# A decoder layer on 8 cores: squares of the sub-layer output summed in pairs on VectorE, and a new order of parts

**Trace summary.** How to read it: one execution, slowest core, us unless ns; L and a number is a source line. 1 busy time by engine, 2 the same in 40 slices (tenths; PEclk the granted TensorE clock), 3 DMA queues, 4 the chain that set the end, 5 groups by cost and what they waited for, 6 DMA issues and landing times.

```text
span 2126.2 us, 41698 instructions; the slowest of 8 cores (2112.4 to 2126.2 us)
## 1 busy us (share of the span) xinstructions
PE 1895.9 (89%) x14744; PEld 1228.6 (58%) x14744; DVE 899.9 (42%) x2061; ACT 1023.0 (48%) x1935; POOL 221.0 (10%) x421
## 2 busy tenths in 40 slices
PE   6889898859989989988869999999999885999996
PEld 3455466645657756756656556656655654655663
DVE  2220457774352152156774342052116777345213
ACT  2232458775643231248886631251234888565122
POOL 1010011100021110001100001001010110000100
PEclk9999899979989989989979999999998997999998
DMA  9599547724399999656864545576553764424541
GB/s 182 95 171 159 85 78 135 128 55 80 73 176 168 171 177 181 109 90 112 143 116 70 126 74 100 90 149 112 97 102 55 128 116 80 79 41 80 100 70 68
DMA packets 78072, 234.91 MB, mean 110 GB/s; under 512 B 8080, under 2 KB 25360, under 8 KB 77456
## 3 DMA queue, kind: packets, MB, share of 16 engines
q0 software_dynamic: 60048, 208.53, 58.4%
q1 hardware_dynamic: 17824, 23.71, 3.9%
HBM read 428.78 MB, written 13.38 MB: 208 GB/s over the span
## 4 chain that ended last, share of the span: by engine, by line
PE 74%; DVE 10%; ACT 6%; DMA 5%; issue 4%; DVEq 0%; POOL 0%; ACTq 0%; SPq 0%; POOLq 0%
PE ps L554 60%; PE ps L723 5%; DMA ring<-wgu 3%; PE ps L576 2%; PE ps L660 1%; ACT L856 1%; PE ps L569 1%; DVE x_b L1128 1%; DVE yg_b L1126 1%; PE ps L637 1%; PE ps L648 1%; PE ps L563 1%; DMA ring<-taps 1%; DVE yg_a L1109 1%; DVE x_a L1128 1%
## 5 line engine op out<-in xcount | busy, mean ns | idle before, releaser
L554 PE MATMUL ps<-yg_a,ring 128*128 128x384 bf16 x2976 | 525.0, 334 | 19.7 <-DMA ring<-wgu 9.4
L554 PE MATMUL ps<-yg_b,ring 128*128 128x384 bf16 (+1 forms) x2976 | 458.1, 310 | 7.0 <-DVE Gp_a L1151 3.4
L554 PEld LDWEIGHTS ps<-yg_a,ring 128*128 128x128 bf16 x2976 | 295.4, 100 | 224.8 <-issue 46.8
L554 PEld LDWEIGHTS ps<-yg_b,ring 128*128 128x128 bf16 x2976 | 290.3, 98 | 151.4 <-issue 11.6
L856 ACT ACT_TABLE_LOAD x173 | 222.0, 1283 | 4.1 <-PEq L311 1.1
L554 PE MATMUL ps<-big_a,ring 128*128 128x384 bf16 x1248 | 214.6, 326 | 0.0
L554 PE MATMUL ps<-big_b,ring 128*128 128x384 bf16 (+2 forms) x1504 | 201.2, 286 | 4.9 <-DMA ring<-kTs 2.5
L1138 DVE TENSOR_TENSOR big_b<-Cp_b,ps 128x384 bf16<-128x384 f32 (+1 forms) x132 | 67.2, 509 | 291.6 <-PE ps L554 279.0
L908 ACT ACTIVATE Cp_a<-ps 128x384 f32<-128x384 f32 x132 | 64.7, 490 | 253.7 <-PE ps L554 243.8
L1138 DVE TENSOR_TENSOR big_a<-Cp_a,ps 128x384 bf16<-128x384 f32 x132 | 72.5, 553 | 250.7 <-PE ps L554 249.8
L554 PEld LDWEIGHTS ps<-big_b,ring 128*128 128x128 bf16 x1504 | 129.9, 98 | 67.1 <-issue 7.6
(11 more groups left out here) (263 smaller groups left out, 2443.7 us busy)
## 6 DMA issues: line engine op xcount, KB each, us to landing
ring<-wgu POOLq DMA_DIRECT2D x132, 512.0 KB, 10.5
ring<-wd POOLq DMA_DIRECT2D x66, 512.0 KB, 6.3
ring<-win POOLq DMA_DIRECT2D x48, 512.0 KB, 9.6
ring<-taps POOLq DMA_DIRECT2D x48, 512.0 KB, 7.9
ring<-wout POOLq DMA_DIRECT2D x24, 512.0 KB, 9.9
ring<-kTs POOLq DMA_DIRECT2D x16, 512.0 KB, 15.8
ring<-vs POOLq DMA_DIRECT2D x16, 512.0 KB, 15.4
ring<-taps POOLq DMA_DIRECT2D x24, 256.0 KB, 7.4
```

The source lines that it names most:

```text
L554: ins = pe.matmul(out, l, m, start=(k == 0), stop=(k == n - 1))
```

**Old kernel.**

| what | value |
|---|---|
| time, median of 3 runs | 2129.95 us (2126.34 to 2131.97) |
| the profiled execution | 2127.77 us, span of its slowest core 2126.2 us |
| span of the cores | 2112.4 to 2126.2 us |
| granted TensorE clock, mean of each core | 0.943 to 0.951 |
| TensorE matmul busy | 1895.9 us, 89% |
| ScalarE busy | 1023.0 us, 48% |
| VectorE busy | 899.9 us, 42% |
| GpSimd busy | 221.0 us, 10% |
| chain that ended last | PE 74%, DVE 10%, ACT 6%, DMA 5%, issue 4% |

**Reference program.**

```python
def rmsnorm(x, g):
    xf = x.astype(jnp.float32)
    y = xf * lax.rsqrt(jnp.mean(xf * xf, axis=-1, keepdims=True) + EPS)
    return (y * g.astype(jnp.float32)).astype(x.dtype)

def decoder_layer(x, conv4_buf, lru_h0, conv31_buf, mem_k, mem_v, p):
    x = x + FFN_RES * rmsnorm(swiglu(rmsnorm(x, p['g_ff1_pre']), ...), p['g_ff1_post'])
    mix, new_conv4, new_h, new_conv31 = token_mixer(rmsnorm(x, p['g_mix_pre']), ...)
    x = x + rmsnorm(mix, p['g_mix_post'])
    x = x + rmsnorm(memory_attention(rmsnorm(x, p['g_mem_pre']), mem_k, mem_v, ...), p['g_mem_post'])
    x = x + FFN_RES * rmsnorm(swiglu(rmsnorm(x, p['g_ff2_pre']), ...), p['g_ff2_post'])
    ...
```

**Modification.** VectorE adds the two bf16 squares of chunks 2k and 2k+1 into a buffer `Gp` that the mixer also uses, and TensorE sums the four pairs. ScalarE's square of chunk d (from d = 2 on) waits for the pair add that freed its buffer, no longer for a matmul; the pair add waits for the matmul that read the pair before last. The sum of a pair is issued after the next even chunk. All three order strings are new from the first turns on; only their beginnings are shown.

```diff
@@ TURNS (the first line of each string)
     "tensor": turns(
-        "a20b11abab4ab3mb3m12a3b4a4b2ababababababababab2a3ba5b8a3ba4b2aba3b2ab2a3b2ab2a3b2ab2a2bab2aba3b3ababab2ab2ab3a8ba2babab2ab2ab2abababab2aba2b"
+        "a20b11ababababababamb2m6babm2b4m2b2am2bababab2a2babababababa7bab8a3ba4b2aba3b2ab2a3b2ab2a3b2ab2a2bab2aba2bab2aba2bab2ab5a6ba3bab2ab2ab2abab2"
...
     "scalar": turns(
-        "a21b12abab4ab2m8bmb3m12a3b4a4b2abababababababababa3baba5b9a4b2ec2ac2babefc2ac3edabd3fcbac4deadbd2fdcbac4deadbd2fdcbcac3dbaded3fbc5a2d2bd3efb"
+        "a21b12abababababam8bamb2m6babm2b4m2b2am2bababab2a2babababababa8bab9a4b2ec2ac2babefc2ac3edabd3fcbac4deadbd2fdcbac4deadbd2fdcbcac3dbaded3fbc2a"
...
     "vector": turns(
-        "a20b11abab4ab3m8b3m12a3b4a4b4a8b8a8b8a2ea2b2e3c2a2fcb2e2f2ec2a2fce2dbdbdf2ecacac2fcde2db2df2ecacac2fcde2db2d2fdfecfca2c3db2de2d3f2ec5fa2d2b2"
+        "a20b11ababababababam8b2m6babm2b4m2b2am2bab2abababa9b9a8b8a2ea2b2e3c2a2fcb2e2f2ec2a2fce2dbdbdf2ecacac2fcde2db2df2ecacac2fcde2db2d2fdfecfca2c3"
...
+        def flat3(ap):
+            return ap.rearrange("p g j -> p (g j)")
@@ tensor_program
-            def postsum(si, tag, g, d):
+            def postsum(si, tag, g, k):
                 n = n_out(g.sid, si, tag)
-                pe.wait_ge(*act_norm("ysq", si, tag, g.sid, d))
-                pe.matmul(ps[g.stat][:, :n], ones[:, :], g.roll[:, d % 2, :n], start=(d == 0), stop=(d == 7)).then_inc(
-                    *pe_norm.up("ysum", si, tag, g.sid, d))
+                pe.wait_ge(*dve_norm("pair", si, tag, g.sid, k))
+                pe.matmul(ps[g.stat][:, :n], ones[:, :], flat3(g.Gp[k % 2][:])[:, :n], start=(k == 0), stop=(k == 3)).then_inc(
+                    *pe_norm.up("ysum", si, tag, g.sid, k))
@@ ffn, mixer and attention of tensor_program
-                    if d:
-                        postsum(si, tag, g, d - 1)
+                    if d and d % 2 == 0:
+                        postsum(si, tag, g, d // 2 - 1)
                 yield start(sid, si, tag, "ys", 0)
-                postsum(si, tag, g, 7)
+                postsum(si, tag, g, 3)
@@ post of scalar_program
                     if d >= 2:
-                        act.wait_ge(*pe_norm("ysum", si, tag, sid, d - 2))
+                        act.wait_ge(*dve_norm("pair", si, tag, sid, d // 2 - 1))
...
-                act.wait_ge(*pe_norm("ysum", si, tag, sid, 7))
+                act.wait_ge(*pe_norm("ysum", si, tag, sid, 3))
@@ post_add of vector_program
+                for k in range(4):
+                    yield end(sid, si, tag, {"f0": "dn", "f1": "dn", "mx": "out", "at": "wo"}[tag], 2 * k + 1) + 1.0
+                    dve.wait_ge(*act_norm("ysq", si, tag, sid, 2 * k + 1))
+                    if k >= 2:
+                        dve.wait_ge(*pe_norm("ysum", si, tag, sid, k - 2))
+                    dve.tensor_tensor(out=flat3(g.Gp[k % 2][:])[:, :n], in0=g.roll[:, 0, :n], in1=g.roll[:, 1, :n], op=ALU.add).then_inc(
+                        *dve_norm.up("pair", si, tag, sid, k))
```

More of the change, by code:

```diff
@@ L44 @@
     "tensor": turns(
-        "a20b11abab4ab3mb3m12a3b4a4b2ababababababababab2a3ba5b8a3ba4b2aba3b2ab2a3b2ab2a3b2ab2a2bab2aba3b3ababab2ab2ab3a8ba2babab2ab2ab2abababab2aba2b"
-        "a3ba2ba7bab7a3b2ababa2bab2abasas2bas2b2s2asb2ab2aba2b4ab2ababsa2ba2sab3sb4sba3basb2a2basbabasb2a2basbabasb2a2basb2a2sb2a2bab2abasb2asbasabas"
-        "bsbasbasabsbasa4sa2sab3sb4sbabababababababababababababa6bababababab2ababababababab3a3ba3ba2b8a7bab2a2bab2aba2bab2a2b2abab2aba3b2ab2a3b2ab2a2"
-        "b2a2b5aba6ba3babababababababab3aba2ba2ba2bab2a9b3ab4aba3b3abab3ababababababab2abab2aba2baba2babab2a3b7a2ba2b3ababa2babababababababababababab"
@@ L49 @@
-        "ab2ababababababab2aba5ba2ba2b4ab3aba2b4abababababababa2babababababababababababababababab2a3ba4bab8a3ba4b2aba3b2ab2a3b2a2b2abab2aba3b2a2b2aba"
-        "b2aba2bab2ab5a8ba3b2ab2ab2ab2abababab2aba2ba3ba2ba7bab7a3b2ababa2bab2ababababab2ab2aba2b3aba2baba2bababa3bab7a2b3abababababababababababababa"
-        "bababababababababababab4"),
-    "scalar": turns(
-        "a21b12abab4ab2m8bmb3m12a3b4a4b2abababababababababa3baba5b9a4b2ec2ac2babefc2ac3edabd3fcbac4deadbd2fdcbac4deadbd2fdcbcac3dbaded3fbc5a2d2bd3efb"
[L54 to L60, removed]
@@ L61 @@
-    "vector": turns(
-        "a20b11abab4ab3m8b3m12a3b4a4b4a8b8a8b8a2ea2b2e3c2a2fcb2e2f2ec2a2fce2dbdbdf2ecacac2fcde2db2df2ecacac2fcde2db2d2fdfecfca2c3db2de2d3f2ec5fa2d2b2"
[L63 to L67, removed]
+        "a20b11ababababababamb2m6babm2b4m2b2am2bababab2a2babababababa7bab8a3ba4b2aba3b2ab2a3b2ab2a3b2ab2a2bab2aba2bab2aba2bab2ab5a6ba3bab2ab2ab2abab2"
@@ new lines @@
+        "ababababa7baba7ba5b7aba3b8asbas2bas2bs2bsbab2aba2b2ab2ab2sa7babasa3ba2b3ab4asba2b7ababasba3basbababababasbababsbabsabsab4asba2sbs2absbsa8ba6"
+        "b6asb2a2b3abababasb2a2basbababababasbabab2abas2b2abababsababsabsba7baba7ba3b15aba3b3aba3b3aba3b3a2ba2bab2a5b8aba8ba2babab2ab2ab2ab2ab2ab2a7b"
+        "aba4ba3bab2aba6bab3a2b10ab2ab2ab2a2b2ab2ab2a7baba5ba2b2ab5aba2b7abababa2babababababababab2ababab2ababababa7baba6ba2b2ab5aba2b7ababababababab"
+        "abababab2abab2ababababababa7baba4ba3b3ab5a2b5ab2a2ba2b2aba2bab2aba2bab2a2ba2b4a2ba2b3ab5a9ba2bab2ab2ab2abab2ab2ab2a7baba6ba6b7aba3b6abababab"
@@ new lines @@
+        "2ab2ab2abababa7baba2b2ab2aba2b2ab5aba2b7abababababababababababababababab2ababababab3"),
+    "scalar": turns(
+        "a21b12abababababam8bamb2m6babm2b4m2b2am2bababab2a2babababababa8bab9a4b2ec2ac2babefc2ac3edabd3fcbac4deadbd2fdcbac4deadbd2fdcbcac3dbaded3fbc2a"
+        "c3dbadedfd2bc2ec3dbdcfcd3c3bd2cfd3ad2ad3a3da4b2ab3ab2ab2aba2b2ababababa8baba7ba8b8aba4b8asb2asb2asbsb3ab3aba2b2ab2ab2sa8baba4bab2ab6a2sba2b7"
+        "abababa3basbabababababababsbababsab4aba2sbsaba3bsa6b2ab4ab3a5ba2b3abababasb2a2babababababasbabab2abasb2abababababsaba2ba6baba4ec2acecbcacb8c"
+        "3b5fdbd3abafecdbcdcdc2d2a2fbecdbcdcdc2d2a2fbecdbcdcdc2d2a2ebfc2ac3dbaded3cbcec3fcdbcdfcdc2d2cdbdfd3ad2ad3a2da6b4a2babab2ab2a2b2ab2ab2a8baba4"
+        "bababab2a9ba4b4a2b12ab3ab3ab2a2b2ab2ab2a8baba5babab7a2ba2b7abababa2babababababababab2ababab2ababababa8baba6babab7a2ba2b7abababababababababab"
+        "ab2abab2ababababababa8baba4ebcab3cb5ebc3abc4b3fadabd3efbc2ac3edabd4cfbcac3deadbd3fcbac4deadbd3cabc2fc2dabd4efbc2ec3dbdfc2d2cdc2bd2cfd3ad2ad3"
+        "a2da6b2abab2ab2ab2aba2b2ab2ababa7baba6ba9b8aba4b6ababab2ab3ab3ab3abababa8baba2b2ab2ababab7a2ba2b7abababababababababababababababab2ababababab"
+        "3"),
@@ new lines @@
+    "vector": turns(
+        "a20b11ababababababam8b2m6babm2b4m2b2am2bab2abababa9b9a8b8a2ea2b2e3c2a2fcb2e2f2ec2a2fce2dbdbdf2ecacac2fcde2db2df2ecacac2fcde2db2d2fdfecfca2c3"
+        "db2de2d3f2efc2a2c3db2de2fd3fecfce2c3db2dcf3cd3c3dcdcf2ad3ad2a3d3a2d2a2ba6b4a3b6ab6ab2aba9ba8b9a4b8a5s2b2s2b2ab4ababa8ba8basa3b8a4b8a2b7ababa"
+        "sba3babababababasb2ab3sab3asabsa8sba8b8a7sb8a2b3abababab2a2basbabababababab3absb2ababsaba8sba8ba2ea2e3c2a2ece2b8c3b10fb2f3db2d2a2f2e3fcdb2cd"
+        "c3da2f2e3fcdb2cdc3d3a2f2e3fcdb2cdc3d3a2e2f2efc2a2c3db2de3d3c2ec3ef3cdb2cdf3c3d3c2dadf2d3ad2a3d4a2dba11b4ab4ab7ab3aba8ba8b9a8b8ab2ab6ababa8ba"
+        "8ba5b8a4b8a2b7abababa2babababababab2ab3ab2aba9ba8ba6b8a4b8a2b7abababababababababab3ab3ababa9ba8ba2ea2e3b8ca2ce3b8c3bcbfb2f3a2dbdbde3f2c2a2fc"
+        "3e2dbdbdecf2ca2fc3de2db2ed3f2cacac3fde3db2d3ca2cfc2fcfdbdbd3e3f2c2fe2c3db2df3c2d3c3dcdcf2ad3ad2a3d4a2da2ba9b4ab6ab6ab2aba8ba8b9a4b8a6b4ab4a9"
+        "ba8ba2babab8a4b8a2b7abababababababababababab2ab2abababa8b9"),
@@ L725, in mixer @@
                     freed((sid, si, "mx", "out", d), [(si, "mx", "out", d)], pe_norm)
-                    if d:
-                        postsum(si, "mx", g, d - 1)
+                    if d and d % 2 == 0:
+                        postsum(si, "mx", g, d // 2 - 1)
                 yield start(sid, si, "mx", "ys", 0)
-                postsum(si, "mx", g, 7)
+                postsum(si, "mx", g, 3)
             def attention(si, g):
@@ L765, in attention @@
                     freed((sid, si, "at", "wo", d), [(si, "at", "wo", d // 2)], pe_norm)
-                    if d:
-                        postsum(si, "at", g, d - 1)
+                    if d and d % 2 == 0:
+                        postsum(si, "at", g, d // 2 - 1)
                 yield start(sid, si, "at", "ys", 0)
-                postsum(si, "at", g, 7)
+                postsum(si, "at", g, 3)
             def head_out(si, g, h, pr):
```

**Outcome.** The edit cost 4.0% of the run time.

| | before | after |
|---|---|---|
| undisturbed executions | 2126.34 to 2132.79 us | 2213.46 to 2218.27 us |
| ratio after / before | | 1.0401, 95% interval 1.0385 to 1.0417 |
| profiled execution | 2127.77 us, span 2126.2 us | 2216.25 us, span 2214.7 us |
| TensorE busy, and idle in the span | 1895.9 and 230.3 us | 1913.6 and 301.1 us |
| granted TensorE clock, mean of each core | 0.943 to 0.951 | 0.930 to 0.934 |

The kernel became 4.0% slower.

What follows compares the result with a forecast made beforehand. The prediction took TensorE as the bound, busy for 89% of the span; 2130 - 14.6 (dropped matmuls) + 5 (added waits) gave about 2120 us. It forecast 2119 us, range 2094 to 2144.

Steps and rivals of the forecast that it cites:

- the new order's worth: All three engines' order strings, also far from the norms: counted as zero, with some 15 us either way.
- the dropped matmuls: Line 569, end of each sub-layer: 96 fewer TensorE matmuls save 14.6 us, nearly all on the path.
- the added waits: End of 24 sub-layers: last square passes VectorE before TensorE, 14 us if nothing hid it; a third counted, 5 us.
- The price of an add: 96 adds on VectorE: 0.56 us each from the nearest row, at most 54 us, off the path by themselves.
- The rival that was named: VectorE's queue holds pair adds; TensorE loses about 1 us in each of 24 sub-layers, about 2140 us; slower: 0.26.

**Why the prediction was wrong.**

**The main cause.** The change made the kernel 4.0% slower (interval 3.85 to 4.17%) through its new order of parts, not through its arithmetic. With the new order and the old eight squares the kernel took 2227.53 us, 1.0412 of the time before on the same chip; with the old order and the new pair adds 2129.48 us, 0.9959.

**The step that failed** is the one that set the new order's worth to zero, "with some 15 us either way", because no row priced it; the forecast of 2119 us rests on the dropped matmuls and the added waits alone. The order by itself cost 4.1%, about 88 us of the 2130.96 us before; the spans of the two profiled executions, 2126.2 and 2214.7 us, are as far apart. There was something to read without a row: the strings are the order in which each engine takes its work. An input-norm sum is one of the eight matmuls by ones that sum the squares of the norm at the input of a sub-layer, in code that the diff doesn't touch; an output group is the matmuls of one output chunk. In the old order one to four output groups of half b stand between the first and the seventh input-norm sum of half a, in nine of the eleven sub-layers of a after the first; in the new order none does, in any of them. The strings show it as runs of seven or eight `a` on TensorE and ScalarE where a's norms are. The prediction looked at the strings only as far as to say that they differ far from the norms too.

**How the order costs time.** Each input-norm sum of half a needs a square that needs a residual chunk, and VectorE delivers a chunk every 1.13 us (two operations of 0.55 and 0.56 us), while the sum itself occupies TensorE for 0.16 us. In the old order the gaps hold output groups of half b, of 2.76 us each in the norm before attention of the first pass. In the new one TensorE stands: its waits in these sums, of both halves, went from 45.2 to 102.2 us. Behind such a sparse stretch the granted clock was lower: in that norm it fell from 1.00 to 0.50 among the sums, where the kernel before kept 1.00 until its sums were done, and the 16 matmuls of the next group took 5.33 us in place of 2.76 us. Over the span, time at the lower level went from 242 to 297 us by the mean clock. Only the part in which TensorE is busy can cost time, 148.5 us before and 182.0 us after by the clock record; at half speed the 33.5 us more do the work of 16.8 us, so that about 17 us are lost there. With the 57 us of waits that is 74 us of the 88.5 us, by estimate. The dropped matmuls work the other way; 14 us of idle time elsewhere, net, and the isolated sums' longer modelled durations make up the rest, and were not taken apart.

**How far this is shown.** That the order is the cause is shown by the two kernels that each take one half of the change. What in the order costs the time is shown in part. Gathering the sums into blocks in the old kernel, with nothing else changed in the arithmetic or in VectorE's order, made it 1.0300 of the time before (2203.02 us); but that edit put up to five groups of b behind the seventh sum, where the new order has at most one, so it is harsher than the new order there and its 3.0 points are no measure of the share. Moving one group of b into each of nine blocks of the new order brought 1.0401 down to 1.0249 (2191.42 us). So undivided sums can cause a loss of this kind, and filling them partly gives back part of it. The rest of the new kernel's loss, 2.5 points, was not isolated by a run. The trace of that partly filled kernel still has 89.1 us of waits in these sums against 45.2 us, and fewer output groups of b are left to fill with (three against five in the norm before attention of the first pass). That the halves run closer together in the new order, and that this explains the rest, is argued, not shown. One part of the loss lies outside the sums: TensorE's wait for the mixer's buffer `Gp` of half a is 34.5 us before, 42.2 us in the kernel after and 43.2 us with the nine groups moved.

**The net of the arithmetic came out as forecast, its parts did not.** The prediction took 14.6 us off for 96 dropped matmuls at their 0.16 us slot, not their 61.2 us of modelled busy time, and put 5 us back for the last add of each sub-layer: 9.6 us, 0.45% (its sum gives 2120.4 us, a little above the 2119 us of the forecast). Alone, in the old order, the pair adds made the kernel 0.41% faster (0.16 to 0.66%). But TensorE waited 21.8 us for pair adds in that run (17.3 us for those of half b), against 4.9 us for the squares before, where 5 us of new waits were counted; these 17 us are more than the 14.6 us taken off. So the agreement of the net is partly luck, and what gave the time back was not isolated.

**The price of an add** was bounded at 0.56 us by a neighbour with f32 inputs; it took 0.358 us. The Trainium skill, "VectorE: DVE Perf Modes", section "The perf-mode tier table (the rule you actually need)", has a two-input elementwise operation at twice the speed when its tensors are bf16 in SBUF, as these are. The trace agrees for the part that grows with the columns, and shows one that does not shrink: 0.358 and 0.290 us for 384 and 256 columns in bf16, 0.554 and 0.420 us in f32. By estimate from these four means that is 0.53 against 1.05 ns a column, and about 0.15 us an operation in both, so that at 384 columns the time falls by a third and not by half.

**The rival that was named did not act.** It said that pair adds wait behind the other half's bursts, that ScalarE's squares and the banks fill up, and that the kernel ends at about 2140 us; its own terms, 14 us and 24 times 1 us on 2130 - 14.6, add up to about 2153 us. One such add did stand behind a burst: half b's third add, in the norm before attention of the first pass of the kernel after, ran at 527.89 us, when its square had been ready since 519.1 us (518.63 + 0.47). But TensorE waited only 6.1 us for adds in the whole kernel, and the new order is as slow without any add (2227.53 us).

**What to carry to other kernels.**

When a diff carries a new issue order beside a new piece of arithmetic, the order is a change of its own: look in it for runs of short, dependent operations on the bounding engine, and ask what stood between them before. Here a chain that is fed every 1.13 us and uses 0.16 us of TensorE a time lost the work that had been interleaved with it, and cost its waits and then a spell at the lower clock for whatever came next. That work has to be there to move: with one group moved into each block, on TensorE and on the engines that feed it, 1.5 of the 4.0 points came back. Time the two parts apart, old arithmetic in the new order and new arithmetic in the old one, before judging either.

**What the runs showed of the hardware.**

In the kernel after, in the norm before attention of the first pass, TensorE's granted clock fell although the engine never stopped for longer than 2.79 us: it was issuing the sums 1.13 us apart when the clock went from 1.00 (2.4 GHz) to 0.50 (1.2 GHz), and the dense group behind them ran its 16 matmuls in 5.33 us in place of 2.76 us. With the sums gathered into blocks in the old order, the group behind them took 4.55 us.
